# First feed-forward layer on the unnormalised residual, with the row of norms and the shift applied at its evacuation

**Profiler page.** How to read it: one execution, slowest core, us unless ns; L and a number is a source line. 1 busy time by engine, 2 the same in 40 slices (tenths; PEclk the granted TensorE clock), 3 DMA queues, 4 the chain that set the end, 5 groups by cost and what they waited for, 6 DMA issues and landing times.

```text
span 1007.8 us, 17346 instructions; the slowest of 8 cores (1005.0 to 1007.8 us)
## 1 busy us (share of the span) xinstructions
PE 933.1 (93%) x6036; PEld 830.1 (82%) x6036; DVE 689.3 (68%) x1657; ACT 552.2 (55%) x1411; POOL 112.6 (11%) x98
## 2 busy tenths in 40 slices
PE   3798998999999999999999999989898799999996
PEld 2767777878888878788878888879797699999996
DVE  4855685866875776767577646568768577777774
ACT  2546667756456665644864554665344465555452
POOL 0343342000100000010000100110021000000000
PEclk9997999999999999999999999999999889999998
DMA  8996475756354446544444533112223345555552
GB/s 256 300 268 251 157 218 204 219 194 193 127 172 152 138 145 220 166 146 147 153 161 151 164 106 111 57 63 85 77 91 106 104 138 180 185 186 180 183 185 63
DMA packets 61255, 161.40 MB, mean 160 GB/s; under 512 B 5488, under 2 KB 6768, under 8 KB 60016
## 3 DMA queue, kind: packets, MB, share of 16 engines
q1 hardware_dynamic: 55840, 142.98, 44.7%
q10 hardware_dynamic: 5328, 17.30, 5.4%
HBM read 142.44 MB, written 17.83 MB: 159 GB/s over the span
## 4 chain that ended last, share of the span: by engine, by line
PE 50%; issue 25%; DVE 13%; ACT 9%; DMA 1%; POOL 0%; ACTq 0%; DVEq 0%; SPq 0%; POOLq 0%
PE acc L559 9%; PE acc L561 9%; PE acc L560 9%; PE pm L567 6%; PE pm L573 5%; ACT mixA L1022 2%; PE pm L578 2%; PE pm L715 1%; PE pm L712 1%; PE pm L718 1%; ACT mixB L1057 1%; DMA xb<-in_xT 1%; ACT hT L997 1%; PE pm L723 1%; ACT w L897 1%
## 5 line engine op out<-in xcount | busy, mean ns | idle before, releaser
L559 PE MATMUL acc<-hT,w 128*128 128x512 f32 (+2 forms) x960 | 357.3, 372 | 12.3 <-DVE hT L1855 4.7
L561 PE MATMUL acc<-hT,w 128*128 128x512 f32 (+2 forms) x960 | 331.3, 345 | 0.0
L560 PE MATMUL acc<-hT,w 128*128 128x512 f32 (+2 forms) x960 | 331.0, 345 | 0.0
L559 PEld LDWEIGHTS acc<-hT,w 128*128 128x128 f32 x960 | 185.8, 194 | 29.8 <-issue 6.4
L561 PEld LDWEIGHTS acc<-hT,w 128*128 128x128 f32 x960 | 184.5, 192 | 22.9
L560 PEld LDWEIGHTS acc<-hT,w 128*128 128x128 f32 x960 | 186.0, 194 | 13.8 <-issue 0.7
L897 ACT ACTIVATE w<-raw 128x512 fp32r<-128x512 f32 x208 | 126.5, 623 | 30.1 <-DMA raw<-in_w_all 27.8
L1664 DVE TENSOR_TENSOR w<-raw,w 128x512 fp32r<-128x512 f32 x176 | 121.0, 692 | 26.0 <-ACT w L897 25.6
L573 PEld LDWEIGHTS pm<-compact,mixA 128*128 128x128 f32 x512 | 65.5, 191 | 10.7 <-DVE compact L1432 3.9
L1360 DVE SCALAR_TENSOR_TENSOR yc<-pg,para,yc 128x512 f32<-128x512 f32 x96 | 73.6, 767 | 0.4
L559 PE MATMUL acc<-hid,w 128*128 128x256 f32 x256 | 72.9, 285 | 0.1
(11 more groups left out here) (260 smaller groups left out, 1596.2 us busy)
## 6 DMA issues: line engine op xcount, KB each, us to landing
raw<-in_w_all SPq DMA_DIRECT2D x104, 512.0 KB, 3.4
w<-w_split SPq DMA_DIRECT2D x96, 512.0 KB, 4.1
w_split<-w SPq DMA_DIRECT2D x32, 512.0 KB, 5.9
late<-in_ada_late ACTq DMA_DIRECT2D x30, 512.0 KB, 4.5
xb<-in_xT SPq DMA_DIRECT2D x8, 1024.0 KB, 9.1
mixA<-in_ada_first SPq DMA_DIRECT2D x12, 512.0 KB, 7.3
mixB<-in_ada_first SPq DMA_DIRECT2D x4, 512.0 KB, 12.3
late<-in_ada_late SPq DMA_DIRECT2D x2, 512.0 KB, 8.1
```

Source lines behind the costliest of these rows:

```text
L559: e.matmul(bank, whi, x[:, 0, :], start=first, stop=False)
L560: e.matmul(bank, whi, x[:, 1, :], start=False, stop=False)
L561: m = e.matmul(bank, wlo, x[:, 0, :], start=False, stop=last)
```

**Starting point.**

- median of 3 runs: 1010.23 us (1009.89 to 1017.43)
- profiled execution, slowest core: 1009.57 us
- its span, first to last instruction: 1007.8 us
- PE busy: 933.1 us (93%)
- PEld busy: 830.1 us (82%)
- DVE busy: 689.3 us (68%)
- ACT busy: 552.2 us (55%)
- POOL busy: 112.6 us (11%)
- mean granted TensorE clock, core 1: 0.978

**Task.**

```python
def rmsnorm(x, w):
    y = x * lax.rsqrt(jnp.mean(x * x, axis=-1, keepdims=True) + NORM_EPS)
    return y * w

def modulate(h, shift, scale):
    return h * (1.0 + scale[:, None, :]) + shift[:, None, :]

...
        x = x + gate_a[:, None, :] * (mixed @ w_out[l])
        h = modulate(rmsnorm(x, norm_mlp_w[l]), shift_m, scale_m)
        x = x + gate_m[:, None, :] * (jnp.square(jax.nn.relu(h @ w_ff1[l])) @ w_ff2[l])
    return rmsnorm(x, norm_final_w)
```

**Patch.** The high and low parts that FF1 reads are made from A2 times `x1`, tile by tile as the output projection evacuates it, and are not normalised. They lie in a tensor of their own, 258 columns wide: the last two columns hold B2, so that each FF1 matmul also gives the shift's part of the product in column 256. The sums, the power and the row of norms are made while FF1 runs: the last sum after six k-steps of its first tile, the row after five k-steps of its second. At an FF1 evacuation VectorE copies the shift column out of the bank and multiplies the bank by the row; ScalarE then makes relu(u + shift), and VectorE (u + shift) times that.

```diff
@@ tensor @@
                 elif kind == FF1:
-                    x = hT[:, :, k, NT - OWN:NT]
+                    x = second_in[:, :, k, :]
                     if i == 0 and y == 0:
-                        e.wait_ge(H2_LO[k % 2], k // 2 + 1)
+                        e.wait_ge(S["h2_lo"], k + 2)
...
             summed_dense(0, range(DELTA_OUT, FIRST_FF))
-            own_row(0)
             for d in range(FIRST_FF * KT, (len(TILES) - FFG) * KT):
                 dense(d)
+                if d == FIRST_FF * KT + 5:
+                    own_sum(0, KT - 1)
+                if d == (FIRST_FF + 1) * KT + 4:
+                    own_row(0)
@@ scalar @@
+            def hidden_relu(g):
+                f = FFG * TILES[g][2] + TILES[g][3]
+                e.wait_ge(S["ff1_scaled"], f + 1)
+                e.wait_ge(S["ff1_evac"], f)
+                e.activation(ffr, ffu[f % 2], ACT.Relu, bias=ffb[:, f % 2:f % 2 + 1]).then_inc(S["ff1_relu"], 1)
...
+                if g == FIRST_FF + 1 and k == 4:
+                    e.wait_ge(S["row2"], 1)
+                    e.activation(rstd_row, bF[:, 0:OWN], ACT.Copy).then_inc(S["row_kept"], 1)
+                    hidden_relu(FIRST_FF)
...
                 if k % 4 == 3 and kind == OUT and n == 1:
                     o = 2 * i + k // 4
                     e.wait_ge(S["out_evac"], KT + o + 1)
+                    e.activation(second_in[:, 0, o, 0:OWN], x1[:, o, :], ACT.Copy, scale=A2[:, o:o + 1]).then_inc(S["h2_hi"], 1)
                     e.activation(sqo[:, o, :], x1[:, o, :], ACT.Square).then_inc(S["sqo_ready"], 1)
-                if k == KT - 1 and kind == FF1:
-                    e.wait_ge(S["w_used"], 2 * g + 2)
-                    e.wait_ge(S["ff1_evac"], FFG * i + y)
-                    e.activation(ffr, acc[:, GROUP_OF[g] % 2, 0:OWN], ACT.Relu).then_inc(S["ff1_relu"], 1)
+                if k == KT - 1 and kind == FF1 and g > FIRST_FF:
+                    hidden_relu(g)
...
-            for j in range(KT):
-                if j % 2 == 0:
-                    e.wait_ge(S["xn2"], j + 1)
-                    e.activation(hf[:, j, :], hf[:, j, :], ACT.Identity, scale=A2[:, j:j + 1],
-                                 bias=B2[:, j:j + 1]).then_inc(S["hf2"], 1)
-                    e.wait_ge(S["hf2"], j // 2 + 1)
-                else:
-                    e.wait_ge(S["hf_odd"], j // 2 + 1)
-                e.activation(hT[:, 0, j, NT - OWN:NT], hf[:, j, :], ACT.Copy).then_inc(S["h2_hi"], 1)
@@ vector @@
                     e.scalar_tensor_tensor(out=x1[:, o, :], in0=acc[:, (GROUP_OF[g] + k // 4) % 2, 0:OWN], scalar=GA[:, o:o + 1],
                                            in1=x1[:, o, :], op0=ALU.mult, op1=ALU.add).then_inc(S["out_evac"], 1)
-                if kind == FF1 and k == KT - 1:
-                    f = FFG * i + y
-                    e.wait_ge(S["w_used"], 2 * g + 2)
-                    if f >= 2:
-                        e.wait_ge(S["hid_lo"], f - 1)
-                    e.wait_ge(S["ff1_relu"], f + 1)
-                    e.scalar_tensor_tensor(out=ffs[:, y % 2, :], in0=bank, scalar=0.0, in1=ffr, op0=ALU.max,
-                                           op1=ALU.mult).then_inc(S["ff1_evac"], 1)
+                    if n == 1 and o:
+                        second_low(o - 1)
+                if kind == FF1 and k == KT - 1 and g > FIRST_FF:
+                    hidden_out(g)
...
+            def second_low(o):
+                e.wait_ge(S["h2_hi"], o + 2)
+                e.scalar_tensor_tensor(out=second_in[:, 1, o, 0:OWN], in0=x1[:, o, :], scalar=A2[:, o:o + 1],
+                                       in1=second_in[:, 0, o, 0:OWN].bitcast(F32), op0=ALU.mult,
+                                       op1=ALU.subtract).then_inc(S["h2_lo"], 1)
+
+            def hidden_out(g):
+                _, _, i, y = TILES[g]
+                f = FFG * i + y
+                bank, u, shift = acc[:, GROUP_OF[g] % 2, :], ffu[f % 2], ffb[:, f % 2:f % 2 + 1]
+                e.wait_ge(S["w_used"], 2 * g + 2)
+                e.wait_ge(S["row_kept"], 1)
+                e.tensor_scalar(shift, bank[:, OWN:OWN + 1], one, None, ALU.mult)
+                e.tensor_tensor(u, bank[:, 0:OWN], rstd_row, ALU.mult).then_inc(S["ff1_scaled"], 1)
+                if f >= 2:
+                    e.wait_ge(S["hid_lo"], f - 1)
+                e.wait_ge(S["ff1_relu"], f + 1)
+                e.scalar_tensor_tensor(out=ffs[:, y % 2, :], in0=u, scalar=shift, in1=ffr, op0=ALU.add,
+                                       op1=ALU.mult).then_inc(S["ff1_evac"], 1)
...
+            second_low(KT - 1)
+            for d in range(FIRST_FF * KT, FIRST_FF * KT + 7):
+                dense(d)
             own_rows(0)
-            for j in range(KT):
-                e.tensor_tensor(hf[:, j, :], x1[:, j, :], bF[:, 0:OWN], ALU.mult).then_inc(S["xn2"], 1)
...
-            for j in range(KT):
-                e.wait_ge(S["h2_hi"], j + 1)
-                e.tensor_tensor(hT[:, 1, j, NT - OWN:NT], hf[:, j, :], hT[:, 0, j, NT - OWN:NT].bitcast(F32),
-                                ALU.subtract).then_inc(H2_LO[j % 2], 1)
```

More of the change, by code:

```diff
@@ L132 @@
     elif _kind == FF1:
-        TAKEN.append(("ff1_evac", FFG * _x + _y + 1))
+        TAKEN.append(("ff1_scaled", FFG * _x + _y + 1))
     else:
@@ L208 @@
 silu_c host_consts wg_split mod_ready shift_ready late_ready
-sq_ready sq_added colsum_ready ms_ready rstd_ready diag_ready row_ready xn_ready hf_ready hf_odd h_hi h_lo_even h_lo_odd
+sq_ready sq_added colsum_ready ms_ready rstd_ready diag_ready row_ready xn_ready hf_ready h_hi h_lo_even h_lo_odd
 gate_rows gate_copied gate_out gate_steps gate_exp gates_done
@@ L220 @@
 qs_out o2_out go_steps go_t mixed_f ms_hi ms_lo
-sqo_ready sums2 ms2_ready rstd2 diag2 row2 xn2 hf2 h2_hi h2_lo_even h2_lo_odd o_ready o_out
+sqo_ready sums2 ms2_ready rstd2 diag2 row2 row_kept h2_hi h2_lo ff1_scaled o_ready o_out
 dve_own
@@ L250, in build @@
         th = sb("th", [P, 2, NT])
+        second = nc.sbuf_tensor("second", [P, 2, KT, OWN + 2], F32R)
+        second_in = second.__enter__()
+        second.__exit__(None, None, None)
         yk4 = sb("yk", [P, 4, NT])
@@ L314, in build @@
         sqo = mixB[:, 0:4, :].rearrange("p a (b n) -> p (a b) n", b=2)
-        hf = mixA[:, 0:4, :].rearrange("p a (b n) -> p (a b) n", b=2)
         ffs, ffr = yqc[:, 0:2, :], yqc[:, 2, :]
+        ffu = yqc[:, 3, :], yq[:, 0, :]
+        rstd_row = flat(rz[:, :, :])
         gate_tanh = rsw
@@ L336, in build @@
         ms2, rstd2 = small[:, 360:362], small[:, 362:364]
+        ffb = small[:, 288:290]
         scol = small[:, 364:380]
@@ L406, in build @@
         H_LO = (S["h_lo_even"], S["h_lo_odd"])
-        H2_LO = (S["h2_lo_even"], S["h2_lo_odd"])
         def ada_slot(i):
@@ L827, in summed_dense @@
                         own_sum(i, o - 2)
-                for o in range(KT - 2, KT):
-                    own_sum(i, o)
+                own_sum(i, KT - 2)
             e.wait_ge(S["const_in"], 16)
@@ L878, in _ @@
             summed_dense(0, range(DELTA_OUT, FIRST_FF))
-            own_row(0)
             for d in range(FIRST_FF * KT, (len(TILES) - FFG) * KT):
                 dense(d)
+                if d == FIRST_FF * KT + 5:
+                    own_sum(0, KT - 1)
+                if d == (FIRST_FF + 1) * KT + 4:
+                    own_row(0)
             summed_dense(1, range(len(TILES) - FFG, len(TILES)))
+            own_sum(1, KT - 1)
             own_row(1)
@@ L952, in dense @@
                     hi(2 * g + k // 4 + LEAD)
-                if k == 1 and TILES[g - 1][0] == FF1:
+                if g == FIRST_FF + 1 and k == 4:
+                    e.wait_ge(S["row2"], 1)
+                    e.activation(rstd_row, bF[:, 0:OWN], ACT.Copy).then_inc(S["row_kept"], 1)
+                    hidden_relu(FIRST_FF)
+                if k == (5 if g == FIRST_FF + 1 else 1) and TILES[g - 1][0] == FF1:
                     hidden_high(*TILES[g - 1][2:4])
@@ L1230, in _ @@
                 mixed_high(HEADS + j)
+            e.wait_ge(S["late_ready"], 1)
+            e.wait_ge(S["o2_out"], 2)
+            e.activation(second_in[:, 0, :, OWN:OWN + 2], B2.unsqueeze(2).to_broadcast([P, KT, 2]), ACT.Copy).then_inc(
+                S["h2_hi"], 1)
             for d in range(DELTA_OUT * KT, FIRST_FF * KT):
                 dense(d)
-            e.wait_ge(S["late_ready"], 1)
-            for j in range(KT):
-                if j % 2 == 0:
-                    e.wait_ge(S["xn2"], j + 1)
-                    e.activation(hf[:, j, :], hf[:, j, :], ACT.Identity, scale=A2[:, j:j + 1],
-                                 bias=B2[:, j:j + 1]).then_inc(S["hf2"], 1)
-                    e.wait_ge(S["hf2"], j // 2 + 1)
-                else:
-                    e.wait_ge(S["hf_odd"], j // 2 + 1)
-                e.activation(hT[:, 0, j, NT - OWN:NT], hf[:, j, :], ACT.Copy).then_inc(S["h2_hi"], 1)
             for d in range(FIRST_FF * KT, len(TILES) * KT):
@@ L1673, in dense @@
```

(20 more changed lines are left out.)

**Predicted.** TensorE, full to nearly the end behind the first feed-forward tile, was taken to bound the kernel; -11.3 us saved plus 1.5, 1.5, 0.6, 1.5 and 5 made about -1 us, leaning to 1007.5 us, range 1000 to 1015.

**After the run.** The kernel now needs 0.65% more time.

The changed kernel takes 1017.48 us (median of 20 runs) against 1011.43 us for the kernel before in the same comparison (median of 20): ratio 1.0065, 95% interval 1.0053 to 1.0077, so about 6.6 us slower. The forecast was 1007.5 us, range 1000 to 1015.

The account below looks back on a forecast made before the run.

Parts of the forecast that it names:

- the price in the tiles: All 32 first-layer tiles: VectorE's shift copy and multiplication precede the relu, lag 0.2 us a tile, 5 us in all.
- way to end slower: First-layer tiles: lag 0.5 us a tile, bundles lose 16 us, kernel takes 1018 us; over 1% slower had chance 0.07.
- the second half tile of the next layer: After four first-layer tiles: it wants the bank after 1.44 us, so each bundle loses about 0.7 us.
- eight bundles: Bundles of four first-layer tiles, each losing about 0.7 us, 5 us over eight.
- The prediction's sum: Whole kernel: -11.3 + 1.5 + 1.5 + 0.6 + 1.5 + 5, about -1 us.
- 9.3 us of gap saved: Ahead of the first feed-forward layer: TensorE starts at about 799 us instead of 808.05.
- ScalarE's scaled copies in the last evacuations: End of output projection: eight new ScalarE copies in the evacuation loop, 1.5 us more wait.
- 2 us of clock: First feed-forward tile: ran at half clock; TensorE keeps its clock, 2 us saved.
- the row, the sums and the wait for the row: Early first layer: row matmul and last sums cost 1.5 us together, first two banks' wait for the row about 1.5.
- Two more columns: First-layer matmuls: two more columns in 768 matmuls of 0.118 us cost 0.6 us.

**Why the prediction was wrong.**

**The main cause.** The kernel became 0.65% slower because each first-layer tile now takes VectorE and ScalarE 3.23 us, where TensorE needs 2.88 us. The two engines wait for each other in a loop: VectorE multiplies the tile by the row of norms; only then ScalarE makes the relu; only then VectorE makes the product of the shifted result and the relu; only then ScalarE makes the high part of that result (the hidden high part) and, behind it in its order, a weight high part; VectorE makes the low part of that one; and only then comes the next multiplication. In each of the seven bundles of four first-layer tiles that are followed by the second layer this ends in two waits of TensorE, and the time from the first matmul of the second layer to the last grows by 12.5 us (176.2 for 163.7). Moving that one low part behind the multiplication, with all arithmetic kept, brought the period to 2.88 us and the stretch to 167.2 us; the old evacuation in the changed kernel brought it to 163.2 us; the new evacuation put into the kernel before raised it to 176.3 us.

**The step that failed is the size of the price in the tiles.** The prediction named the place and the mechanism in part: VectorE's idle time would stay, since it is the relu's, and the work would no longer fit. But it put the lag at 0.2 us a tile and 5 us in all; measured were 0.35 us a tile (3.23 less 2.88) and 12.5 us, 1.8 us a bundle for the 0.7 forecast. No working stood behind the 0.2: its own figures, 2.17 us of work, 0.53 us added and 0.71 us of idle time kept, make 3.41 us, a lag of 0.5, which it gave only to its way to end slower. Measured, 0.65 us of VectorE's idle time stayed and 0.4 to 0.5 us of work was added. Two more things were missed. It never followed the loop through ScalarE, though this loop is why the idle time is of no use for other work. And it charged only the second half tile of the next layer: TensorE waited 0.38 us there, and 0.85 us more at the third, for the first evacuation of the second layer, which stands behind the backlog. These 1.2 us of waits cost 1.7 us, since the trace counts a wait from the end of a matmul that is shown 0.28 us long, while matmuls otherwise start 0.12 us apart. The prediction counted eight bundles; seven had the waits, as the first layer's first two bundles follow each other directly.

**Direction and range.** The prediction's sum was -1 us, and it leaned 1.7 us below that, since the bundles might lose less. They lost more: the forecast was slightly faster, the kernel got 6.6 us slower. That it stayed within 1%, to which 0.80 was given, says little, as the term that decided was out by more than a factor of two. The way to end slower was the right mechanism with too little weight (0.07 for over 1% slower): it named a lag of 0.5 us, 16 us in the bundles and 1018 us; the lag was 0.35 us, the loss 12.5 us and the time 1017.5 us.

**The gain at the boundary was nearly right in size.** Forecast were 9.3 us of gap saved, less 1.5 us for ScalarE's scaled copies in the last evacuations, so 7.8 us; the stretch from the output projection's second half to the first layer became 6.9 us shorter. From the last matmul of the output projection to the first of the first layer 8.9 us were saved (2.3 us for 11.2), and the copies cost 2.0 us: the last matmul groups of the output projection started 2.49 us apart instead of 2.09, and TensorE waited 0.5 us four times for evacuations. The scaled copy takes 0.51 us behind its wait, the square that stood there before 0.42. The Trainium skill, "ScalarE: Activation LUTs", section "What ACT_TABLE_LOAD costs", says that each per-partition pointer operand adds about 93 ns to an activation; the trace's 0.09 us agrees, though the two operations differ in their function too.

**Clock, row and first banks.** In the eight tiles behind the boundary 2 us of clock were to be won and about 3 us spent on the row, the sums and the wait for the row. The clock did stay at 1.00 (0.91 before), and the first tile, 4.86 us before, shows the 2 us. The stretch became 0.6 us longer (25.0 to 25.6), but 1.1 us of that is the loop again, in its last three tiles (3.2 us each for 2.88). With only the low part moved behind the multiplication it took 24.4 us: row, sums and first banks cost 1.4 us, half of the forecast.

**Two more columns cost nothing measurable.** 0.6 us were forecast for 258 columns in place of 256. With the old evacuation and 258 columns the long stretch took 163.2 us, for 163.7 us with 256.

**Amount of work against order of work.** With the relu taken first from the bank, so that it hangs on nothing of VectorE's, and VectorE's work the same (129.9 us busy for 130.9), the stretch took 166.6 us. So 9.6 us of the price are the loop's, and the amount of work is worth at most the other 3.4 us over the 163.2 of the old evacuation. Filling VectorE's 0.65 us idle time with a low part that was due anyway gained nothing (176.7 us, period 3.22 us), because the loop was as long as before: the idle time was a sign of the loop, not the cost. The Trainium skill, "Perfetto Trace Analysis", section "Identifying the Most-Contended Engine", has the most contended engine found by occupancy. Here VectorE was busy 130.9 of 176.2 us, 74%, and ScalarE 49%, while together they set the pace; the measured waits decide, not the shares. The Trainium skill, "Perfetto Trace Analysis", section "Optimization Strategy", advises to find what a gap of the engine in question waits for and to make that dependency start sooner; the gaps to follow were TensorE's 0.38 and 0.85 us, not VectorE's 0.65 us, which was filled without gain.

**What is left with either cure.** The relu first and the low part moved leave 3.4 and 4.0 us over the 163.2 us of the old evacuation. In both kernels TensorE still waits once in each of seven bundles for the first evacuation of the second layer, 0.25 and 0.34 us as the trace counts it. By start times such a wait costs 0.49 and 0.57 us, and seven of them make the 3.4 and the 4.0 us. That this wait is the whole of the rest is worked out from the trace; no run takes it away by itself. Nor was it tested whether the loop would fit without the weight high part: VectorE's hidden low part, ahead of the weight low part, ends at almost the same time (875.70 us for 875.68), so taking out the high part alone would gain little by this reading.

**What to carry to other kernels.**

When an evacuation gets one more operation, don't ask whether the engine has idle time for it, but walk from that operation through the other engine's queue back to it, at each step to what must end last before the next can start, and compare the sum with TensorE's time for a tile: 3.23 us against 2.88 us was the main loss here. If the loop is longer, first look for work within it that need not be there: one low part moved to the other side of the multiplication gave 9 us back. Price a lag where the backlog is collected, which is at every boundary where banks turn faster, not at one of them only.

**What the runs showed of the hardware.**

Idle time that is filled can come back elsewhere at nearly the same length: with 0.65 us filled on VectorE, 0.48 us stood before another operation, and the period went from 3.23 to 3.22 us. And a wait costs TensorE more than the idle time that the trace shows: around a wait of 0.38 us, at a granted clock of 1.00, two matmuls started 0.66 us apart in place of 0.12, and the next one 0.19 us behind in place of 0.12, 0.61 us in all. With the same 0.23 us added to each wait, the waits of the changed kernel (13.1 us), with the relu first (3.4) and with the low part moved (4.0) come out within 0.1 us of what their stretches have over the 163.2 us of the old evacuation (13.0, 3.4 and 4.0).
